# A planned order for each engine, and the sample tile's gathers ahead of the prompt tile's

## The chip, the cores and the metric

The kernel runs on one core of a Trainium2 chip. The metric is the time of one execution on the device in microseconds (us). The kernel before has a median of 1786.9 us over 3 runs.

The engines that matter here are PE (TensorE, all matrix products), DVE (VectorE), ACT (ScalarE), POOL (GpSimd, which here only issues gathers) and SP (which issues the other transfers). Each engine walks through its own list of instructions in the order in which the program wrote it, and waits on semaphores for the others.

## The reference

Two layers of a decoder run over a prompt of 256 tokens and over 8 sample tokens that share the weights. The model width is 1024. A layer, cut to what matters:

```python
proj = rmsnorm(x, norm1) @ w_in          # q, k, v, output gate, pooling input, gates
x = x + concat(mlstm(q, k, v, ...), pool(u, ...)) @ w_out
xn = rmsnorm(x, norm2)
q = (xn @ wq).reshape(T, 8, 2, 128)      # 8 heads, two half queries each
s = einsum('thcd,chkd->thck', q, keys)   # 128 keys for each half
sv, si = top_k(s, 16)                    # the best 16 of each half
cand = sv[:, :, 0, :, None] + sv[:, :, 1, None, :]
top, sel = top_k(cand, 16)               # the best 16 pairs of a head
gate = softmax(top)
act = gelu(einsum('td,thkd->thk', xn, u_tab[eidx]))
x = x + einsum('thk,thkd->td', gate * act, v_tab[eidx])
x = x + sigmoid(x @ w_gate) * (p @ w_ple)
```

Each token thus chooses 8 x 16 = 128 of 16,384 experts, and reads a row of 1024 numbers from each of the tables u and v for every one of them. After the second layer a last rmsnorm gives the outputs. The final states of the mixer are outputs too.

## The kernel before

**Tiles and passes.** Three tiles go through two layers: A and B are the two halves of the prompt (128 tokens each, one token to a partition), S is the sample tile (8 tokens, each spread over 16 partitions, its lanes). Tiles 0, 1, 2 are A, B, S in the first layer, and 3, 4, 5 in the second. Four passes share the dense weights: `PASS_TILES = [[0], [1, 2], [3], [4, 5]]`, that is A, then B with S, then A, then B with S.

**Dense weights.** SP loads them in pieces of 1 MB ("halves", tile `wring`, L1316 in the code) into a ring of three; PE multiplies with them on L889 (tiles A, B) and L886 (S). A half is free when the pass's last tile has used it.

**Experts.** The rows of u and v lie side by side, so one gather (POOL, an indirect DMA, L1399) fetches 128 rows of 8 KB, 1 MB in all, into one of `RING = 8` slots of the tile `rows`. There are 528 of them: 64 for each of two parts of each A and B tile, 8 for each S tile. A gather waits for its index (`turn_index` or, for S, `turn_s`, both written by DVE on L2047 and L2059) and for its slot. Behind it come, for each gather:

- `dots` on DVE (`take_dots`, L2068): the product of the u rows with the tile's normalised input, which PE has broadcast into the PSUM tile `shown` (step `show`, L1177 for A and B, L1182 for S);
- `dots` on ACT (`dots_weights`): gelu (L1582), the gate (L1587), and the folding weights `weighted` (L1591 for S, L1593 for A and B);
- `vals` on PE (L1202 for A and B, L1198 for S): the weighted sum of the v rows into the PSUM tile `acc`. Its end frees the slot, and gather n + 8 may be issued.

After the last gather of a part a `place` step takes `acc` to x (ACT L1604, PE L1212, DVE L2080; for S only DVE L2074).

**Stages.** Everything else is a "stage" step. In front of the experts: `turn`, `norm`, `gates`, `project`, the mixer, `mix`, then the ranking (`query` L889, `turn_pq` L1087, `match` L1098, `rank` on DVE L1921 to L1955, `lists`, `pairs`, `best` on DVE L1921 to L2011, `soften` L2024 to L2035, `choose` L2042, `turn_index`, `turn_prob`, `turn_s`). The ranking goes two heads at a time; the first two heads of pass 0 go singly. `turn` on DVE is L1662. Behind the experts: `turn3` (PE L865, ACT L1611), `gate` (PE L889, L886 against four halves; ACT sigmoid L1619), `embed` (PE L1239 for A and B, L1235 for S, from the tile `emb`; DVE L2098, L2099), `apply` (DVE L2087, L2088), and at the end the last norm (ACT L1414 and L1419, DVE L1696). While the gathers of pass p run, the kernel does the back of pass p-1 and the front of pass p+1.

**What sets the order.** `make_schedule` (L568) makes one common list, `SCHEDULE`. `woven` merges two lists: the gathers' steps of a pass from `groups_of(p)` (dots n, then vals n-1), and the stage steps. At each turn it takes the head of one of them, by a small model of the clock of each engine (`Clocks`). A step is appended whole, with all its engines. PE, ACT, DVE and SP then all walk through that same list, each picking its own instructions out of it:

```python
for e in SCHEDULE:
    if e[0] in do:
        do[e[0]](*e[1:])
```

So if step X stands ahead of step Y in the list, X stands ahead of Y on every engine. Within a pass the gathers of B stand ahead of those of S (`gathers`, L259).

Of the kernel before, what the change touches and what calls it, by code (L numbers as in the profile page):

```python
# [42 lines left out]
RING = 8  # L43
# [3 lines left out]
WRING = 3  # L47
BANKS = 5
# [224 lines left out]
def groups_of(p):  # L273

    out, behind = [], None

    def summed():
        out.append(("vals", *behind))
        if behind[2] + 1 == EACH[KIND[behind[0]]]:
            out.append(("place", *behind[:2]))  # L280

    for g in GATHERS:
        if g[0] not in PASS_TILES[p]:
            continue
        if g[2] == 0:
            out.append(("show", *g[:2]))
        out.append(("dots", *g))
        if behind:
            summed()
        behind = g  # L290
    summed()
    return out
# [4 lines left out]


def ready_for(group, placed):

    kind, t = group[:2]
    if kind == "show":
        return ("norm", t, "turn2") in placed
    if kind in ("dots", "vals") and KIND[t] == "S":
        return ("turn_s", t) in placed
    if kind in ("dots", "vals"):
        head = head_of_gather(t, group[3])
        stage = "turn_prob"
        return any(e[:2] == (stage, t) and e[2] <= head < e[3] for e in placed)
    return True  # L310
# [16 lines left out]
    "final": (("ACT", 1.7),), "apply": (("DVE", 1.4),), "show": (("PE", 1.8),), "dots": (("DVE", 1.31), ("ACT", 1.0)),  # L327
    "vals": (("PE", 0.9),), "place": (("ACT", 0.7), ("PE", 1.8), ("DVE", 1.3))}
# [24 lines left out]
PATIENCE = 0.3  # L353
MARGIN = 8.0
HOLD = 0
URGENT, URGENT_IDLE, PACE = 8, 0.5, 0.8
RANKING = ("rank", "sources", "lists", "pairs", "best", "soften", "choose", "turn_index", "turn_prob")
ROW, HALF_LOAD, ISSUE, FLIGHT, SIGNAL = 2.5, 2.5, 1.0, 3.0, 0.1

# [4 lines left out]
class Clocks:  # L364

    def __init__(self):
        self.at = {"PE": 0.0, "ACT": 0.0, "DVE": 0.0}
        self.done, self.halves, self.half_free = {}, [], []
        self.banks = [0.0] * BANKS
        self.landed, self.freed = [], {}  # L370
        self.pool = self.dma = 0.0

    def issue(self):

        while len(self.landed) < len(GATHERS):
            n = len(self.landed)
            ready = self.known(n)
            slot = self.freed.get(n - RING, None if n >= RING else 0.0)
            if ready is None:
                return "index"  # L380
            if slot is None:
                return "slot"
# [3 lines left out]
        return None  # L386

    def known(self, n):

        t, part, i = GATHERS[n]  # L390
        return self.done.get(("turn_s", t) if KIND[t] == "S" else ("turn_index", t, head_of_gather(t, i)))

    def indices_left(self):

        n = len(self.landed)
        known = n
        while known < len(GATHERS):
            if self.known(known) is None:
                break
            known += 1  # L400
        return known - n

    def first(self, e):

        stage, t = e[0], tile_of(e)
        ready = max([self.done.get((n, t), 0.0) for n in NEEDS.get(stage, ())], default=0.0)
        if stage == "turn" and t >= 3:
            ready = self.done["embed", t - 3]
        if stage == "values" and KIND[t] == "B":
            ready = max(ready, self.done["state", t - 1])  # L410
        if stage in ("project", "mix", "query", "gate", "embed"):
            n = self.halves.index(half_key(e)) if half_key(e) in self.halves else len(self.halves)
            if half_key(e) != APART:
                ready = max(ready, self.half_free[n - WRING][1] if n >= WRING else 2.0 * HALF_LOAD)
        if stage == "dots":
            n = PLACE[e[1:]]
            if n >= len(self.landed):
                return None
            ready = max(ready, self.landed[n])
        if stage == "vals":  # L420
            ready = max(ready, self.done[("dots", *e[1:])])
        return ready

    def steps(self, e):

        stage, small = e[0], KIND[tile_of(e)] == "S"
        out = SMALL[stage] if small and stage in SMALL else STEPS[stage]
        if stage in ("project", "query", "gate", "mix") and e[{"gate": 3}.get(stage, 3)] == 0:
            out = out[:1]
        if stage == "query" and e[1] == 0 and e[2] in (0, FIRST):  # L430
            out = tuple((engine, us / 2) for engine, us in out)
        if stage == "norm" and e[2] == "turn2":
            out = out[:-1] + (("DVE", 2.9 if small else 1.7),)
        if stage == "match" and small and e[2] < 3:
            out = ()
        if stage == "values" and KIND[e[1]] == "B":
            out = (("PE", 1.2), ("ACT", 1.6)) + out
        if stage == "rank":
            out = (("DVE", 0.4 + 1.2 * (e[3] - e[2])),)
# [1808 lines left out]
```

How the kernel before makes its waits and increments, by code:

```python
        def emptied(eng, *name):  # L827
            b, n = use[name]
            eng.wait_ge(bank_free[b], n + 1)
# [3 lines left out]
            def opened(*name):  # L834
                b, n = len(uses) % BANKS, len(uses) // BANKS
                uses.append(name)
                use[name] = (b, n)
                if n:
                    pe.wait_ge(bank_free[b], n)
                return banks[b]
# [4 lines left out]
            def half(e):  # L846
                n = HALF_OF[e]
                if e == APART:
                    pe.wait_ge(last_half_in, 16)
                    return last_half
                pe.wait_ge(half_in[n % WRING], 16 * (n // WRING + 1))
                return wring[:, n % WRING]
# [45 lines left out]
            def turn(t):  # L899
                if t == 0:
                    pe.wait_ge(x_in, 16)
                    pe.wait_ge(ident_in, 16)
                if t == 1:
                    pe.wait_ge(x_rest_in, 32)
                if t >= 3:
                    pe.wait_ge(x_gated, t - 2)
                turn_rows("turn", t)
# [1 line left out]
            def norm(t, stage):  # L909
                if KIND[t] != "S":
                    return
                pe.wait_ge(squared, 2 * layer_of(t) + ("turn", "turn2", "final").index(stage) + 1)
                ps = opened("norm", t, stage)
                closed(pe.matmul(ps[:, 0:1], const("lane_sum"), squares[:, :], start=True, stop=True), "norm", t, stage)
# [21 lines left out]
            def cumulate(t):  # L936
                if t == 0:
                    pe.wait_ge(consts_in, 16)
                pe.wait_ge(lf_ready, t + 1)
```

## Time and profile before

| | |
|---|---|
| median of 3 runs (lowest to highest) | 1786.9 us (1786.53 to 1787.43) |
| the profiled execution's own time | 1792.79 us |
| span of its trace | 1790.6 us |
| granted TensorE clock, mean | 0.824 |
| busy share PE, DVE, ACT, POOL | 76%, 55%, 39%, 28% |
| moved by DMA | 687.26 MB, 384 GB/s over the span |
| gathers (q0) | 553.68 MB |
| 40 slices of the DMA, busy tenths | 7697699999989999999999799999999989999992 |

The last row is the one to read first: each digit is a fortieth of the span (44.8 us), and a 9 is a slice in which the 16 DMA engines were busy for 90% of the time or more. The clock is the share of full speed (2.4 GHz) that PE was granted.

### The profile page before, as it was taken

What the parts mean: (1) busy time and instruction counts of PE and PEld (TensorE: products, weight loads), DVE (VectorE), ACT (ScalarE), POOL (GpSimd) and SP (SyncE); (2) the same over time, 40 slices, a digit from 0 to 9 for tenths busy, and PEclk for the clock granted to TensorE, in tenths of its full rate; (3) what the DMA queues carried; (4) which work ended last, traced back from release to release, by engine and by line L of the source; (5) the groups of instructions that cost most, each with busy time, mean ns of one, the idle gap of its engine ahead of it and who ended that gap; (6) DMA issues with size and microseconds to landing.
All of it is one profiled execution on the core that took longest, in us unless ns stands there. A gap on an engine that the chain in (4) does not pass through costs nothing. (4 is left out here: it accounts for less than half of the span.)

```text
span 1790.6 us, 19308 instructions
## 1 busy us (share of the span) xinstructions
PE 1364.3 (76%) x6310; PEld 501.9 (28%) x6310; DVE 992.0 (55%) x2540; ACT 692.9 (39%) x1965; POOL 498.0 (28%) x532
## 2 busy tenths in 40 slices
PE   7967689788948879757767897898756677777766
PEld 3523134333413333211113433443311211111113
DVE  1373754756883455875443436668874344555443
ACT  2234435334433453333332645343343333333334
POOL 0031232232222223224332222222333133333330
PEclk9968599889979989986668898899877865676678
DMA  7697699999989999999999799999999989999992
GB/s 309 239 375 306 244 426 428 378 399 426 424 349 377 426 427 417 427 387 392 427 426 422 284 418 421 377 422 416 410 349 427 378 342 427 427 427 427 427 427 116
DMA packets 96737, 687.26 MB, mean 384 GB/s; under 512 B 11104, under 2 KB 12640, under 8 KB 14318
## 3 DMA queue, kind: packets, MB, share of 16 engines
q0 software_dynamic: 76032, 553.68, 74.8%
q1 hardware_dynamic: 20606, 132.36, 18.3%
q8 instruction: 50, 0.82, 0.2%
q14 instruction: 49, 0.40, 0.1%
HBM read 679.87 MB, written 6.59 MB: 383 GB/s over the span
## 5 line engine op out<-in xcount | busy, mean ns | idle before, releaser
L1202 PE MATMUL acc<-rows,weighted 128*64 128x512 f32 x2048 | 699.5, 789 | 268.6 <-ACT weighted L1593 257.2
L2068 DVE SCALAR_TENSOR_TENSOR rows<-rows,shown 128x1024 f32<-128x1024 f32 x528 | 632.7, 1220 | 381.5 <-DMA rows<-in_uv,index_B 249.5
L1399 POOL DMA_INDIRECT rows<-in_uv,index_A x256 | 242.4, 947 | 722.6 <-PE acc L1202 585.7
L889 PE MATMUL bank<-wring,turned 128*128 128x512 f32 (+1 forms) x840 | 385.5, 607 | 8.7 <-DMA wring<-in_w 7.7
L1399 POOL DMA_INDIRECT rows<-in_uv,index_B x256 | 240.4, 939 | 496.6 <-PE acc L1202 474.4
L1202 PEld LDWEIGHTS acc<-rows,weighted 128*64 128x64 f32 x2048 | 134.6, 162 | 731.1 <-ACT weighted L1593 619.7
L889 PEld LDWEIGHTS bank<-wring,turned 128*128 128x128 f32 x840 | 157.7, 196 | 207.6 <-issue 197.3
L1582 ACT ACTIVATE dots_B<-dots_B 128x1 f32<-128x1 f32 x256 | 51.6, 202 | 359.8 <-DVE rows L2068 354.6
L1582 ACT ACTIVATE dots_A<-dots_A 128x1 f32<-128x1 f32 x256 | 51.3, 200 | 267.5 <-DVE rows L2068 253.9
L1593 ACT ACTIVATE weighted<-consts,dots_A 128x64 f32<-128x64 f32 x256 | 89.0, 348 | 8.4
L1593 ACT ACTIVATE weighted<-consts,dots_B 128x64 f32<-128x64 f32 x256 | 89.0, 348 | 8.4
L1587 ACT ACTIVATE dots_A<-dots_A,share_A 128x1 f32<-128x1 f32 x256 | 75.3, 294 | 8.3
L1587 ACT ACTIVATE dots_B<-dots_B,share_B 128x1 f32<-128x1 f32 x256 | 75.3, 294 | 8.3
L1582 ACT ACT_TABLE_LOAD x41 | 52.6, 1283 | 49.1 <-DVE rows L2068 48.8
L886 PE MATMUL bank<-wring,turned_s 128*32 128x128 f32 x1632 | 56.1, 280 | 0.5 <-issue 0.5
L886 PEld LDWEIGHTS bank<-wring,turned_s 128*32 128x32 f32 x1632 | 43.0, 112 | 36.5 <-issue 36.3
L2068 DVE DVE_READ_ACCUMULATOR rows<-rows,shown 128x1 f32 x528 | 43.5, 82 | 0.0
L1212 PE MATMUL bank<-summed,consts 128*64 128x512 f32 x32 | 18.7, 714 | 13.6 <-ACT summed L1604 13.6
L1534 ACT ACTIVATE qk<-bank,inv 128x512 f32<-128x512 f32 (+1 forms) x17 | 11.2, 656 | 39.9 <-PE bank L889 39.8
L1239 PE MATMUL bank<-wring,emb 128*128 128x512 f32 x32 | 16.7, 669 | 11.3 <-issue 11.3
L1198 PE MATMUL acc<-rows,weighted 128*32 128x256 f32 x128 | 13.1, 511 | 16.0 <-ACT weighted L1591 15.8
L1921 DVE MAX8 top<-scratch 128x8 f32<-128x128 f32 x66 | 14.6, 281 | 18.5 <-ACT scratch L1553 17.8
(312 smaller groups left out, 999.6 us busy)
## 6 DMA issues: line engine op xcount, KB each, us to landing
wring<-in_w SPq DMA_DIRECT2D x107, 1024.0 KB
out_sample<-scratch SPq DMA_DIRECT2D x2, 2128.5 KB, 11.9
scratch<-in_c_s SPq DMA_DIRECT2D x2, 2064.0 KB, 16.0
rows<-in_uv,index_A POOLq DMA_INDIRECT x256
rows<-in_uv,index_B POOLq DMA_INDIRECT x256
keys<-in_keys SPq DMA_DIRECT2D x2, 1024.0 KB
gain<-in_gain SPq DMA_DIRECT2D x3, 640.0 KB
consts<-in_consts SPq DMA_DIRECT2D x1, 1243.0 KB, 11.9
```

Source lines behind the costliest of these rows:

```text
L886: ins = pe.matmul(ps[lane_group(g), 0:P], turned["S"][:, 4 * h + c, :], w[:, c, g * P:(g + 1) * P], start=first, stop=end, skip_group_chec ...
L889: ins = pe.matmul(ps[:, part], turned["A"][:, 4 * h + c, :], w[:, c, part], start=first, stop=end, skip_group_check=True)
L1198: ins = pe.matmul(acc[lane_group(g), 0:HALF], weighted[:, n % STATS, 0:LANE], by_lane[:, :, g, :], start=first, stop=end, skip_group_check ...
L1202: ins = pe.matmul(acc[c * 64:(c + 1) * 64, :], weighted[:, n % STATS, :], row[:, c * BLOCK:(c + 1) * BLOCK], start=first, stop=end, skip_g ...
L1212: closed(pe.matmul(ps[part * 64:(part + 1) * 64, :], const("ident")[:, c * 64:(c + 1) * 64], summed[:, :], start=True, stop=True), "place" ...
L1239: ins = pe.matmul(ps[:, :], emb[:, c, 0:P], w[:, 2 * j + c, :], start=(c == 0), stop=(c == 1))
L1399: pool.indirect_dma_start(out=rows[:, n % RING, :], out_offset=None, in_=a["uv"], in_offset=bass.IndirectOffsetOnAxis(ap=index[kind][:, pa ...
L1582: after(act.activation(of_row, of_row, ACT.Gelu_apprx_tanh))
L1587: after(act.activation(of_row, of_row, ACT.Copy, scale=share[kind][:, part, i:i + 1]))
L1593: ins = act.activation(weighted[:, n % STATS, :], const("fold"), ACT.Copy, scale=of_row)
L1921: highest = [marked(dve.max(values[:, 0:half], src)) for values, _, src in lists]
L2068: dve.scalar_tensor_tensor(u, u, 1.0, shown[:, :, :], ALU.mult, ALU.mult, accum_out=dots[kind][:, part, i:i + 1]).then_inc(u_used, 1)
```

## The change

Each tile's gathers still come in the same number, with the same instructions on every engine. Three things are different.

1. `gathers` walks a pass's tiles in reverse, so in passes 1 and 3 S's 8 gathers stand ahead of B's 128.
2. The common list is no longer what the engines walk through. A `Planner` places single steps on single engines: the gathers' dots and vals are two lines of their own, the stages others. Of the heads that can begin within 0.2 us of the soonest it takes the one with the lowest rank. Ranking steps come first when one of the next 8 gathers has no index yet; dots and vals come ahead of the stages when less than `RUNWAY` = 7 us of transfers are issued and not done; then the stages; then dots and vals.
3. PE, ACT and DVE walk `ORDER["PE"]`, `ORDER["ACT"]`, `ORDER["DVE"]`. The sorted `SCHEDULE` still orders SP's transfers.

```diff
 def gathers():
-    return [(t, part, i) for p in range(4) for t in PASS_TILES[p] for part in range(PARTS[KIND[t]]) for i in range(EACH[KIND[t]])]
+    return [(t, part, i) for p in range(4) for t in PASS_TILES[p][::-1] for part in range(PARTS[KIND[t]]) for i in range(EACH[KIND[t]])]
...
-    "final": (("ACT", 1.7),), "apply": (("DVE", 1.4),), "show": (("PE", 1.8),), "dots": (("DVE", 1.31), ("ACT", 1.0)),
-    "vals": (("PE", 0.9),), "place": (("ACT", 0.7), ("PE", 1.8), ("DVE", 1.3))}
+    "final": (("ACT", 1.7),), "apply": (("DVE", 1.4),), "show": (("PE", 1.8),), "dots": (("DVE", 1.25), ("ACT", 0.9)),
+    "vals": (("PE", 1.1),), "place": (("ACT", 0.7), ("PE", 1.8), ("DVE", 1.3))}
...
+ROW, ALONE, SHARED, ISSUE, FLIGHT, SIGNAL, TABLE = 2.47, 3.5, 5.0, 1.25, 2.7, 0.1, 1.3
+AHEAD, RUNWAY = 8, 7.0
...
+    def rank_of(self, line, e, short, dry):
+
+        if line is self.ranked:
+            return 0 if short else 3
+        if e[0] in ("dots", "vals", "show", "place"):
+            return 1 if dry else 3 if e[0] in ("show", "place") else 4
+        return 2
+
+    def plan(self):
+
+        while True:
+            self.issue()
+            short, best = self.short_of_heads(), None
+            now = min(self.at.values())
+            for engine in self.at:
+                dry = self.dma - self.at[engine] < RUNWAY
+                found = []
+                for line in self.lines:
+                    head = line.head(engine)
+                    at = head and self.ready(*head)
+                    if at is not None:
+                        found.append((max(at, self.at[engine]), self.rank_of(line, head[0], short, dry), line, head))
+                if not found:
+                    continue
+                soonest = min(f[0] for f in found)
+                first = min((f for f in found if f[0] <= soonest + 0.2), key=lambda f: f[1])
+                if best is None or first[0] < best[0]:
+                    best = (first[0], engine, first[2], first[3])
...
-    out, clocks = [], Clocks()
-    woven([], first[:ready], clocks, out)
-    woven(groups_of(0), first[ready:], clocks, out, alone, others)
-    woven(groups_of(1), stage_back(0) + stage_front(2), clocks, out)
-    woven(groups_of(2), stage_back(1) + stage_front(3), clocks, out)
-    woven(groups_of(3), stage_back(2) + stage_back(3), clocks, out)
-    return out
+    lines = [Line([e for e in early if e not in silent])]
+    lines += [Line([e for e in rest if e not in silent and e[0] not in RANKING] + alone, lines[:1]),
+              Line([e for e in rest if e[0] in RANKING], lines[:1])]
+    ranked = lines[-1]
+    for part in (others, third, fourth, closing):
+        lines.append(Line([e for e in part if e not in silent], tuple(lines[1:])))
+    lines += [Line(dots_line()), Line(vals_line())]
...
+    return sorted(entries, key=lambda e: planner.begun[e]), planner.order, planner
...
-            for e in SCHEDULE:
+            for e in ORDER["PE"]:
```

(The last edit stands three times, for PE, ACT and DVE.) The new program's lines stand 57 later than those of the old: L1202 there is L1259 here, L2068 is L2125.

**Place 1: PE in pass 0, where the first query begins.** `turned` is the transposed input, L865 the transposition, L889 the query, L1087 and L1098 its keys, L1144 the index and the gate going out, and L1177 the broadcast `show` of A's first part. Before:

```order
L865 MATMUL bank<-consts,x_a 128x128 x8
L889 MATMUL bank<-wring,turned 128x256 x8
L1087 MATMUL bank<-consts,qk 128x128 x2
L1098 MATMUL bank<-keys,q_t 128x128 x2
...
L1144 MATMUL bank<-chosen,consts 64x8 x4
L1144 MATMUL bank<-prob,consts 64x8 x4
L1177 MATMUL shown<-xn_a,consts 64x512 x4
```

The change:

```order
L922 MATMUL bank<-consts,x_a 128x128 x8
L1234 MATMUL shown<-xn_a,consts 64x512 x4
L946 MATMUL bank<-wring,turned 128x256 x8
L1144 MATMUL bank<-consts,qk 128x128 x2
L1155 MATMUL bank<-keys,q_t 128x128 x2
...
L1201 MATMUL bank<-chosen,consts 64x8 x4
L1201 MATMUL bank<-prob,consts 64x8 x4
```

The broadcast, which reads `xn_a`, stood behind the first head's gate and now stands ahead of the first query.

**Place 2: DVE in pass 0, where tile B's first transposition (`turn`, L1662) meets the ranking of heads 2 to 5.** L2068 is the dots, L1672 and L1673 the root's inverse, L1705 and L1709 the gates. Before:

```order
L2047 CAST index_A<-bank 128x2x16
L2068 SCALAR_TENSOR_TENSOR rows,dots_A<-rows,shown 128x1024
L1789 COPY state<-bank 128x258 x2
L1798 COPY den<-state 1x1
L2068 SCALAR_TENSOR_TENSOR rows,dots_A<-rows,shown 128x1024 x7
L1662 TENSOR_TENSOR turned<-bank,cols 128x512 x2
L1662 TENSOR_TENSOR turned_s<-bank,cols 128x256
L1672 RECIPROCAL inv<-r_root 128x1
L1673 TENSOR_SCALAR inv<-inv 128x1
```

The change:

```order
L1719 TENSOR_TENSOR turned<-bank,cols 128x512 x2
L2104 CAST index_A<-bank 128x2x16
L2081 COPY base<-best 128x2
L2082 TENSOR_TENSOR best<-best,base 128x32
L1719 TENSOR_TENSOR turned_s<-bank,cols 128x256
L2125 SCALAR_TENSOR_TENSOR rows,dots_A<-rows,shown 128x1024
L1729 RECIPROCAL inv<-r_root 128x1
L1730 TENSOR_SCALAR inv<-inv 128x1
L2125 SCALAR_TENSOR_TENSOR rows,dots_A<-rows,shown 128x1024
```

Seven dots in a row ahead of the transposition became single dots between the small steps, and the transposition stands ahead of the index.

**Place 3: PE at the end of pass 2 (A's back half) and SP's transfers there.** L1212 is `place`, L865 `turn3`, L889 the gate, L1239 and L1235 the two tiles' `embed`. PE before:

```order
L1212 MATMUL bank<-summed,consts 64x512 x2
L1177 MATMUL shown<-xn_b,consts 64x512 x4
L865 MATMUL bank<-consts,x_a 128x128 x8
L889 MATMUL bank<-wring,turned 128x512 x16
L1239 MATMUL bank<-wring,emb 128x512 x4
L1202 MATMUL acc<-rows,weighted 64x512 x4
L1239 MATMUL bank<-wring,emb 128x512 x4
L1235 MATMUL bank<-wring,emb 32x128 x16
```

PE with the change:

```order
L1269 MATMUL bank<-summed,consts 64x512 x2
L1255 MATMUL acc<-rows,weighted 32x256 x12
L922 MATMUL bank<-consts,x_a 128x128 x8
L1255 MATMUL acc<-rows,weighted 32x256 x4
L946 MATMUL bank<-wring,turned 128x512 x16
L1234 MATMUL shown<-xn_b,consts 64x512 x4
L1255 MATMUL acc<-rows,weighted 32x256 x4
L1296 MATMUL bank<-wring,emb 128x512 x4
L1255 MATMUL acc<-rows,weighted 32x256 x12
L1296 MATMUL bank<-wring,emb 128x512 x4
```

SP before:

```order
L1316 DMA wring<-in_w 128x2048 [waits bank_full4]
L1382 DMA out_y<-x_a 128x1024 [waits x_final]
L1370 DMA emb<-in_emb 128x2x160 [waits bank_full4]
L1316 DMA wring<-in_w 128x2048 [waits bank_full3]
L1303 DMA scratch<-in_w 128x2048 [waits samples_stored,index_ready]
```

SP with the change:

```order
L1373 DMA wring<-in_w 128x2048 [waits bank_full4]
L1427 DMA emb<-in_emb 128x2x160 [waits bank_full4]
L1373 DMA wring<-in_w 128x2048 [waits bank_full3]
L1439 DMA out_y<-x_a 128x1024 [waits x_final]
L1360 DMA scratch<-in_w 128x2048 [waits samples_stored,index_ready]
```

On PE all 32 products of S's eight gathers (4 for each) stand between `place` and the second `embed`, 12 of them between the two embeds, where 4 of B's (two gathers) stood; on SP the store of A's output stands behind the load of `emb`.

## Rows read from the trace of the kernel before

**Rows 1.** Busy time by stretch: us, PE, PEld, DVE, ACT, POOL, PEclk, DMA share, GB/s
```profile
0.00:95.00 95.00, 80.42 (x264) 43.31 (x264) 25.74 (x99) 23.38 (x37) 0.40 (x5) 0.98 0.72 270
95.00:230.00 135.00, 90.51 (x428) 37.77 (x430) 85.00 (x298) 60.30 (x149) 37.77 (x40) 0.71 0.81 318
230.00:975.00 745.00, 580.28 (x2696) 217.58 (x2698) 448.53 (x1178) 294.44 (x844) 218.89 (x233) 0.86 0.99 409
975.00:1040.00 65.00, 60.38 (x481) 27.81 (x473) 22.23 (x45) 32.43 (x73) 12.42 (x13) 0.89 0.82 319
1040.00:1405.00 365.00, 285.29 (x1549) 114.12 (x1550) 233.27 (x630) 145.16 (x420) 108.53 (x115) 0.86 0.99 406
1405.00:1450.00 45.00, 31.06 (x116) 12.08 (x114) 13.68 (x23) 17.20 (x43) 8.50 (x9) 0.89 0.75 293
1450.00:1756.00 306.00, 217.94 (x584) 39.36 (x585) 153.26 (x250) 105.45 (x368) 111.53 (x120) 0.67 1.01 427
1756.00:1790.60 34.60, 18.39 (x205) 9.84 (x203) 10.27 (x21) 14.50 (x32) 0.00 (x0) 0.78 0.07 27
```

**Rows 2.** The costliest groups: the issues of A's gathers, busy, mean ns, idle and releaser
```profile
L1399 POOL DMA_INDIRECT rows<-in_uv,index_A x256 | 242.4, 947 | 722.6 <-PE acc L1202 585.7
```

**Rows 3.** Timeline of PE, DVE and POOL at the first gathers: start, us, [idle before <-releaser]
```profile
75.22 3.48 PE L889 MATMUL bank<-wring,turned 128*128 128x256 f32 x15
76.47 1.28 DVE L1686 SCALAR_TENSOR_TENSOR xn_a<-x_a,inv,gain 128x1024 f32<-128x1024 f32 x1
97.99 3.66 PE L1177 MATMUL shown<-xn_a,consts 128*64 128x512 f32 x8
94.81 1.07 POOL L1399 DMA_INDIRECT rows<-in_uv,index_A  x1 [94.36 <-DVE index_A L2047]
```

**Rows 4.** Timeline of DVE, 162 to 203 us
```profile
162.73 1.42 DVE L1662 TENSOR_TENSOR turned<-bank,cols 128x512 f32<-128x512 f32 x2 [13.33 <-PE bank L865]
175.89 0.19 DVE L2034 TENSOR_REDUCE shares<-best 128x2 f32<-128x32 f32 x1 [4.31 <-ACT best L1575]
202.91 0.18 DVE L2034 TENSOR_REDUCE shares<-best 128x2 f32<-128x32 f32 x1 [5.71 <-ACT best L1575]
```

**Rows 5.** Busy time of two stretches with ranking (columns as in rows 1)
```profile
505.00:545.00 40.00, 22.56 (x88) 7.25 (x88) 33.72 (x112) 17.86 (x51) 11.53 (x13) 0.69 0.82 313
1285.00:1335.00 50.00, 26.14 (x98) 8.02 (x100) 38.44 (x126) 20.52 (x60) 16.14 (x17) 0.70 0.89 342
```

**Rows 6.** Timeline of POOL and PE at the end of pass 1
```profile
995.79 1.19 POOL L1399 DMA_INDIRECT rows<-in_uv,index_A  x1 [29.18 <-PE acc L1202]
1018.35 1.94 PE L1202 MATMUL acc<-rows,weighted 128*64 128x512 f32 x8
```

**Rows 7.** Timeline of SP's queue and PE at the end of pass 2
```profile
1430.47 0.76 SPq L1370 DMA_DIRECT2D emb<-in_emb  x1
1433.48 5.66 PE L1239 MATMUL bank<-wring,emb 128*128 128x512 f32 x8 [11.33 <-issue]
```

**Rows 8.** Timeline of PE, DVE and ACT in the last 55 us
```profile
1736.02 1.98 PE L1202 MATMUL acc<-rows,weighted 128*64 128x512 f32 x4 [0.48 <-ACT weighted L1593]
1736.26 1.22 DVE L2068 SCALAR_TENSOR_TENSOR rows<-rows,shown 128x1024 f32<-128x1024 f32 x1 [1.24 <-DMA rows<-in_uv,index_B]
1738.49 1.08 PE L1202 MATMUL acc<-rows,weighted 128*64 128x512 f32 x4 [0.49 <-ACT weighted L1593]
1741.97 1.08 PE L1202 MATMUL acc<-rows,weighted 128*64 128x512 f32 x4
1766.74 1.04 ACT L1414 ACTIVATE xn_b<-x_b 128x1024 f32<-128x1024 f32 x1
1767.89 1.28 ACT L1419 ACT_TABLE_LOAD   x1
1769.18 0.29 ACT L1419 ACTIVATE r_root<-r_in,consts 128x1 f32<-128x1 f32 x1
1778.88 0.38 ACT L1611 ACTIVATE turned_s<-bank 128x256 f32<-128x256 f32 x1 [2.56 <-PE bank L865]
```

More of the change, by code:

```diff
@@ new lines, with __init__, head @@
+class Line:
+    def __init__(self, entries, after=()):
+        self.entries, self.after = entries, after
+        self.left = {engine: [(e, i) for e in entries for i, step in enumerate(steps_of(e)) if step[0] == engine] for engine in ("PE", "ACT", "DVE")}
+        for queue in self.left.values():
+            queue.reverse()
+    def head(self, engine):
+        if any(line.left[engine] for line in self.after) or not self.left[engine]:
+            return None
+        return self.left[engine][-1]
@@ L376, in issue @@
             n = len(self.landed)
[L377 to L382, printed above, removed]
+            ready = self.known(n, "turn_index")
+            slot = self.finish_of(("vals", *GATHERS[n - RING])) if n >= RING else 0.0
+            if ready is None or slot is None:
+                return
             self.pool = max(self.pool, ready, slot) + ISSUE
@@ L385, in issue, with short_of_heads @@
             self.landed.append(self.dma)
[L386 to L393, printed above, removed]
-        n = len(self.landed)
[L396 to L403, printed above, removed]
-        stage, t = e[0], tile_of(e)
[L406 to L414, printed above, removed]
+    def short_of_heads(self):
+        n = len(self.landed)
+        return any(self.known(k, "turn_prob") is None for k in range(n, min(len(GATHERS), n + AHEAD)))
@@ L415, in first, with start_of @@
+    def start_of(self, e):
+        stage, t = e[0], tile_of(e)
+        waits = [self.finish_of(n) for n in self.needs.get(e, ())]
+        if stage == "show":
+            nth = PARTS_IN_ORDER.index(e[1:])
+            waits.append(self.finish_of(("norm", t, "turn2")))
+            if nth:
+                waits.append(self.ended.get((("dots", *PARTS_IN_ORDER[nth - 1], EACH[KIND[PARTS_IN_ORDER[nth - 1][0]]] - 1), 0)))
         if stage == "dots":
             n = PLACE[e[1:]]
-            if n >= len(self.landed):
-                return None
@@ L419, in first @@
-            ready = max(ready, self.landed[n])
+            waits += [self.landed[n] if n < len(self.landed) else None, self.finish_of(("show", *e[1:3])), self.known(n, "turn_prob")]
         if stage == "vals":
[L421 to L439, printed above, removed]
-        if stage == "best":
-            out = (("DVE", 1.0 + 2.5 * (e[3] - e[2])),)
-        return out
```

334 lines of the change are left out of this document (189 added, 145 removed).

## The prediction

> **What bounds the kernel now.** I read the stretches first. From 1450 to 1756 us the DMA engines run without a gap at 427 GB/s [rows 1]; that is the pace at which a gather of 1 MB takes about 2.47 us. The whole execution moves 687.26 MB, which at that pace would take 1609.5 us of the span of 1790.6. So 181 us are time in which the DMA engines carried too little, and the kernel is bound by its transfers wherever it is not in such a hole. The length of a stretch times (1 - GB/s / 427) shows where the holes are [rows 1]: 34.9 us before the first gather (0 to 95), 34.5 in 95 to 230, 31.4 in 230 to 975, 16.4 at the end of pass 1 (975 to 1040), 17.9 in 1040 to 1405, 14.1 at the end of pass 2 (1405 to 1450), 0 in the plateau, 32.4 in the tail. The four in the middle and the end of pass 1 and 2 make 114 us; only these can be won by a better order. What makes them is seen in the group of the gathers' issues: of 722.6 us that POOL sat idle before A's gathers, 585.7 ended when a vals on PE freed a slot [rows 2]. In the plateau such a wait is harmless, because eight gathers are under way. In a hole it means that no vals came for longer than eight gathers last, about 20 us.
>
> **The head: +5 us.** The first gather is issued at 94.81 [rows 3], and everything behind it is late by what it is late. Before, the first query begins on PE at 75.22, while DVE makes `xn_a` from 76.47 to 77.75 [rows 3]. The change puts the broadcast of `xn_a` ahead of that query, so PE waits 2.5 us for it and then spends on the broadcast between 2 us and the 3.66 us that it takes at 97.99 at half clock [rows 3]. The DMA has nothing to do meanwhile that could be done earlier. That gives 4.6 to 6.2 us; I take 5. Only if the query's 256-column products end up waiting for weights anyway would it be less, and then 3.
>
> **95 to 230 us: -10.** DVE waits 13.33 us for B's transposition, behind seven dots of its own list and with the dots of landed gathers queued behind it, and 4.31 and 5.71 us for ACT's exponentials of the ranking [rows 4]: 23.3 us in which dots could run, since one common list puts the same neighbours on every engine. The change spreads single dots between these small steps. Not all is won: the transposition now stands ahead of an index cast, and ACT's gelu and exponential need different tables. By the stretch's own DVE load, 85.0 of 135 us [rows 1], there is room for all of the 23; I take under half, since the ranking's chain of PE, ACT and DVE steps is as long as before and the first heads feed eight gathers at a time. Ends: -23 and +5 (the transposition late, with the index behind it).
>
> **The ranking in the middle (230 to 975 and 1040 to 1405): -19 of 49.3.** In two such stretches DVE is busy for 33.7 of 40 and 38.4 of 50 us [rows 5] while 10.7 and 10.0 us of transfers are lost. If DVE were never idle there, 6.3 and 11.6 us would come off, that is most of one hole and all of the other: about 60% of what is lost, were every idle moment usable. I take 40%. Ends: -34, and +10 where ranking steps are packed tighter than before.
>
> **End of pass 1: -11 of 16.4.** PE does eight gate pieces, two tiles' embed and a broadcast without one vals, and POOL waits 29.18 us until 995.79 [rows 6]; then come 22 us in which few vals run until the next pair at 1018.35 [rows 6]. With the change three single vals stand inside that block and six behind it (one vals is 2 rows of the order's products), and S's eight gathers are long done. Each vals gives the DMA 2.47 us. Three inside and an earlier start of the rest fill two thirds of 16.4. Ends: -16 and 0.
>
> **End of pass 2: -11 of 14.1.** SP issues the load of `emb` at 1430.47, directly behind the store of `x_a`, which waits for A's last norm; PE waits 11.33 us for it before B's embed [rows 7], and the vals behind that embed wait too. The changed SP list has the load first, and the slots of three S gathers are freed between the two embeds. The 11.33 us go, save for what else the vals wait for; 11 of 14.1 is my value. Ends: -14 and 0.
>
> **The tail: +6.** Before, S is last: B's last part is through long before the final landing at about 1756, and 34.6 us follow [rows 1]. Now B's last gather is the last landing, and all of B's back half comes behind it. From a landing (dots at 1736.26) to the end of its vals at 1739.57 are 3.3 us; from B's last vals (ends 1743.05) to the square of the last norm at 1766.74 are 23.7; square, table and root take to 1769.47, 2.7 [rows 8]. Only then does ACT take S's transposed input, and from there to the end of the span it is 11.7 us (1778.88 to 1790.6) [rows 8]. The sum is 41.4; some 1 us falls away with S's dots that stood between B's steps. 40.5 against 34.6 is +6. Ends: +3 and +12 (PE at half clock in the gate products).
>
> ACT's table loads stand on that path three times, sigmoid, root and sigmoid again. The row shows 1.28 us for one, and the next instruction begins 0.01 us behind it (1767.89 + 1.28, then 1769.18) [rows 8], so nothing is added to the spans above. The Trainium skill, "ScalarE: Activation LUTs", section "What ACT_TABLE_LOAD costs", gives 1283 ns for the load and some 1380 ns for a drain on top. The load agrees with the trace, the drain does not show in it, and the measurement decides; by the page the tail would be about 4 us longer and the sum 1751 by an estimate.
>
> **The sum.** +5 - 10 - 19 - 11 - 11 + 6 = -40. The profiled execution took 1792.79 us for its span of 1790.6, and is 5.9 above the median of 1786.9; the holes are those of any run, so I set the difference against the median: **1747 us**. What costs nothing: the number of instructions is the same, and the dense weights come in the same order.
>
> **Rivals.**
>
> A, the plan holds throughout. Of the 114 us in the middle only 30 are left, the ranking's DVE peaks and the pass ends: -84 + 11 = -73, **1714 us**. For it: POOL, DVE and ACT have much idle time in each hole [rows 1], and the planner lets each engine move on alone. Against: its durations are constants, while a vals takes 1.08 or 1.98 us with the clock [rows 8].
>
> B, the idle time only moves. Ranking steps have low rank until one of the next eight gathers lacks its index, then the highest; they are then packed into fewer gathers' time. DVE would be full there, and the dots would starve. Only the two pass ends are won: -22 + 5 + 6 = -11, **1776 us**. For it: DVE is at 84% in a ranking stretch already [rows 5].
>
> C, slower: too thin a runway. Dots and vals come ahead of stages only when under 7 us of transfers are left. From a landing to a freed slot takes 3.3 us [rows 8], the issue 0.95 [rows 2], and the planner itself reckons 2.7 until the data flow: 7.0, with no reserve. A dense step of about 3.7 us that PE takes up a moment before (an embed took 5.66 [rows 7]), or a vals at half clock, 0.9 us longer [rows 8], then leaves the DMA empty. There are 107 dense pieces; with a gap at some 40 of them of 1.5 us this costs 60, and the sum becomes +20: **1807 us**. It decides from 1.0 us per gap. Against: where before the rows show a hole, it came from blocks without any vals, and such blocks get shorter.
>
> D, the orders differ but the waits stay: what was late on one engine waits for the same partner on the other, and head and tail are as before. **1787 us**.
>
> **Chances.** Forecast 0.56, A 0.14, B 0.10, C 0.14, D 0.06. A measurement of this kernel can tell about 0.2%, 3.6 us, from no change. The forecast, A and B are faster by more: 0.80; D within: 0.06; C slower: 0.14. The forecast alone spans 1727 to 1768 by half of its terms' ends. The range from 1713 to 1792 holds it, B and D, about half of A, and little of C: 0.18 is left out.
>
> **What would show it.** In the changed profile: the first gather at about 100 us; DVE's wait before the transposition of B under 5 us; GB/s over 360 in the stretches at the ends of passes 1 and 2, and no wait of PE for `emb`; the ranking stretches at over 370 GB/s; a tail of about 40 us from the last landing, with S's transposed input behind B's root. The prediction is wrong if gaps of 1 to 2 us stand at many dense pieces on a DMA that is otherwise full (C), if DVE is full through the ranking and the DMA is not (B), or if the middle loses under 40 us (A).

## The result, and the profile after

The change takes a median of 1778.14 us (1776.28 to 1780.82, 4 runs) against 1787.16 us for the kernel before beside it: a ratio of 0.9949, with an interval of 0.9932 to 0.9966. That is 9 us faster, where 40 were forecast. The profiled execution has a span of 1778.6 us, 12.0 less than before [rows 1].

To see where the time went, both traces are cut at the same points of the work and not at the same times: at the issue of gathers 0, 36, 252, 288, 396, 420 and 527 (the last). These are the stretches of before, in time per engine; the first number behind the window is its length, the last two are DMA share and GB/s:

```profile
0.00:94.80 94.80, 80.42 (x264) 43.31 (x264) 25.61 (x99) 23.38 (x37) 0.20 (x4) 0.98 0.72 270
94.80:225.50 130.70, 86.01 (x380) 35.67 (x382) 82.72 (x294) 58.12 (x141) 34.38 (x36) 0.70 0.80 314
225.50:919.50 694.00, 545.74 (x2520) 208.17 (x2516) 424.88 (x1137) 279.03 (x792) 203.75 (x216) 0.88 0.98 408
919.50:1056.20 136.70, 115.62 (x808) 46.63 (x809) 55.33 (x102) 55.17 (x147) 33.99 (x37) 0.84 0.92 376
1056.20:1387.10 330.90, 256.11 (x1403) 102.56 (x1401) 219.82 (x606) 135.68 (x394) 101.94 (x108) 0.86 0.99 404
1387.10:1479.40 92.30, 64.61 (x196) 19.39 (x196) 34.66 (x58) 31.52 (x91) 22.64 (x24) 0.77 0.88 361
1479.40:1743.30 263.90, 187.04 (x504) 31.66 (x504) 132.61 (x216) 90.15 (x320) 100.21 (x107) 0.66 1.01 427
1743.30:1790.60 47.30, 28.71 (x240) 14.48 (x240) 16.33 (x33) 19.81 (x45) 0.94 (x1) 0.84 0.32 133
```

And those of the change:

```profile
0.00:100.40 100.40, 84.64 (x272) 44.80 (x272) 25.64 (x99) 23.38 (x37) 0.22 (x5) 0.97 0.68 255
100.40:218.70 118.30, 104.52 (x703) 50.17 (x704) 85.03 (x301) 65.00 (x153) 34.23 (x36) 0.93 0.99 404
218.70:908.50 689.80, 533.85 (x2283) 196.07 (x2281) 425.62 (x1131) 267.13 (x779) 204.56 (x217) 0.83 0.98 401
908.50:1031.20 122.70, 105.91 (x660) 39.32 (x660) 58.34 (x104) 59.03 (x156) 33.68 (x36) 0.86 1.00 414
1031.20:1367.00 335.80, 263.57 (x1466) 105.56 (x1454) 218.13 (x603) 133.20 (x387) 101.72 (x109) 0.84 0.99 401
1367.00:1455.10 88.10, 58.96 (x292) 20.69 (x292) 35.06 (x57) 33.54 (x92) 22.42 (x24) 0.81 0.90 374
1455.10:1718.50 263.40, 185.95 (x440) 29.67 (x440) 132.70 (x216) 90.55 (x322) 100.24 (x108) 0.66 1.01 427
1718.50:1778.60 60.10, 42.35 (x208) 17.73 (x208) 16.33 (x30) 17.71 (x42) 0.90 (x1) 0.70 0.26 109
```

With the prediction's own measure, length times (1 - GB/s / 427), the us of transfers lost are:

| stretch (gathers) | before | change | difference | forecast |
|---|---|---|---|---|
| head (to 0) | 34.9 | 40.4 | +5.5 | +5 |
| 0 to 36 | 34.6 | 6.4 | -28.2 | -10 |
| 36 to 252 and 288 to 396, with the ranking | 48.7 | 62.4 | +13.7 | -19 |
| 252 to 288, end of pass 1 | 16.3 | 3.7 | -12.6 | -11 |
| 396 to 420, end of pass 2 | 14.3 | 10.9 | -3.4 | -11 |
| from the last issue, tail | 32.6 | 44.8 | +12.2 | +6 |

The differences sum to -12.8, close to the -12.0 of the two spans. Single entries are less sure than that: in the six traces of planned orders with a `RUNWAY` of 7 and eight slots (this one and five of the runs below), the first 36 gathers lose between 5.2 and 12.8 us, and the long stretches with the ranking between 62.4 and 71.3. All of them lie above the 48.7 of before. So much was won, in the first 36 gathers more than thought, and most of it was given back: in the long stretches between, and in the tail.

The head went as forecast. PE and POOL at the first query and the first gather, which answer to [rows 3]:

```profile
77.25 2.43 PE L1234 MATMUL shown<-xn_a,consts 128*64 128x512 f32 x8 [2.71 <-DVE xn_a L1743]
100.38 1.07 POOL L1456 DMA_INDIRECT rows<-in_uv,index_A  x1 [99.93 <-DVE index_A L2104]
```

PE waits 2.71 us for `xn_a` and spends 2.43 on the broadcast; the first gather is 5.6 us later than at 94.81 [rows 3].

At the end of pass 2, SP's queue and PE, which answer to [rows 7]:

```profile
1407.71 0.55 SPq L1427 DMA_DIRECT2D emb<-in_emb  x1
1421.02 6.55 PE L1296 MATMUL bank<-wring,emb 128*128 128x512 f32 x8 [12.28 <-issue]
```

The load of `emb` is indeed no longer behind the store. Yet PE still waits 12.28 us before the second embed, and it seems for the load itself, though the profile names no releaser: the load is issued at 1407.71, and PE begins at 1421.02, 13.3 us later. Before, PE began 3.0 us after the issue [rows 7], but then hardly anything was left ahead of it: in these 3 us the DMA engines moved 0.7 MB (230 GB/s), about the store of A's output and this load. In the change they carry 403 GB/s between issue and begin.

The tail, on DVE, PE and ACT, which answers to [rows 8]:

```profile
1733.95 1.22 DVE L2125 SCALAR_TENSOR_TENSOR rows<-rows,shown 128x1024 f32<-128x1024 f32 x1 [1.20 <-DMA rows<-in_uv,index_B]
1738.86 3.68 PE L1269 MATMUL bank<-summed,consts 128*64 128x512 f32 x4 [0.70 <-ACT summed L1661]
1745.32 11.71 PE L946 MATMUL bank<-wring,turned 128*128 128x512 f32 x24
1762.75 1.06 ACT L1471 ACTIVATE xn_b<-x_b 128x1024 f32<-128x1024 f32 x1 [1.60 <-DVE x_b L2145]
1765.21 0.29 ACT L1476 ACTIVATE r_root<-r_in,consts 128x1 f32<-128x1 f32 x1
1765.54 0.39 ACT L1668 ACTIVATE turned_s<-bank 128x256 f32<-128x256 f32 x1
```

The last landing is at 1733.95; to the end of the span are 44.7 us, against 40.5 forecast and 34.6 before. S's transposed input stands right behind B's root, as the order said. The path is the one that was added up; what was short is PE's time on it. `place` takes 3.68 us here, and the granted clock behind the last issue is 0.70, against 0.84 before. The same `place` before:

```profile
1744.78 1.93 PE L1212 MATMUL bank<-summed,consts 128*64 128x512 f32 x4 [1.73 <-ACT summed L1604]
```

There PE had B's gate pieces and S's vals to do while S's last gathers landed, at a granted clock of 1.00 (1743.3 to 1756.0); here it comes straight from the single vals of the plateau, at 0.66, and `place` itself runs at 0.50 (1738.8 to 1742.5).

In the long stretches POOL waits again and again for a vals, as here beside the ranking of pass 3's tiles. Behind POOL's rows stand some of ACT and PE from about the same time, and the busy time of 5 us of it (columns as in the stretches above):

```profile
1226.69 0.94 POOL L1456 DMA_INDIRECT rows<-in_uv,index_A  x1 [11.56 <-PE acc L1259]
1232.22 0.94 POOL L1456 DMA_INDIRECT rows<-in_uv,index_A  x1 [4.60 <-PE acc L1259]
1237.87 0.94 POOL L1456 DMA_INDIRECT rows<-in_uv,index_A  x1 [4.71 <-PE acc L1259]
...
1216.57 0.35 ACT L1650 ACTIVATE weighted<-consts,dots_A 128x64 f32<-128x64 f32 x1
1227.33 3.60 PE L946 MATMUL bank<-wring,turned 128*128 128x512 f32 x8
1230.86 1.08 PE L1259 MATMUL acc<-rows,weighted 128*64 128x512 f32 x4
1232.88 3.70 PE L946 MATMUL bank<-wring,turned 128*128 128x512 f32 x8
1236.51 1.08 PE L1259 MATMUL acc<-rows,weighted 128*64 128x512 f32 x4
...
1230.00:1235.00 5.00, 5.00 (x44) 2.17 (x43) 4.96 (x24) 0.50 (x2) 0.94 (x1) 1.00 0.58 182
```

A gather lasts 2.47 us, so one vals in 5 us lets the store of issued gathers shrink. The vals at 1230.86 had its weights since 1216.92 (ACT L1650); PE took two more dense query pieces ahead of it, the last at 1227.33, and the DMA falls to 182 GB/s. Most of the loss lies in such small pieces: cut into slices of 5 us, the long stretches have some thirty that lose 0.7 to 3 us each, and one that loses 4.7 (753.7 to 758.7, with DVE busy for 4.8 of 5 us). Long waits did not go away: POOL's longest in these stretches is 32.03 us (until 604.98), against 24.91 before. It is cheap, since the DMA carried other transfers meanwhile: gathers 128 to 160 lose 4.6 us, against 3.0 before. PE and DVE both read full in the slice shown, so a rival has to be ruled out by experiment.

### The profile page after: what moved, and what is told of

Same layout as the page of the kernel before. It is cut to its first block and busy times, and to the rows that moved or that the text cites. A ratio compares the mean times of both kernels' runs of the same rounds, so it can differ in the third digit from the quotient of the medians.

```text
span 1778.6 us, 19300 instructions
## 1 busy us (share of the span) xinstructions
PE 1379.7 (78%) x6310; PEld 504.0 (28%) x6310; DVE 996.9 (56%) x2540; ACT 689.5 (39%) x1963; POOL 498.0 (28%) x532
## 5 line engine op out<-in xcount | busy, mean ns | idle before, releaser
L2125 DVE SCALAR_TENSOR_TENSOR rows<-rows,shown 128x1024 f32<-128x1024 f32 x528 | 638.7, 1221 | 597.6 <-DMA rows<-in_uv,index_B 306.6
L1259 PE MATMUL acc<-rows,weighted 128*64 128x512 f32 x2048 | 713.5, 801 | 245.0 <-ACT weighted L1650 235.1
L946 PE MATMUL bank<-wring,turned 128*128 128x512 f32 (+1 forms) x840 | 391.5, 615 | 16.1 <-DMA wring<-in_w 15.8
L1259 PEld LDWEIGHTS acc<-rows,weighted 128*64 128x64 f32 x2048 | 134.5, 163 | 738.6 <-ACT weighted L1650 622.7
L1650 ACT ACTIVATE weighted<-consts,dots_A 128x64 f32<-128x64 f32 x256 | 89.0, 348 | 8.4
L1650 ACT ACTIVATE weighted<-consts,dots_B 128x64 f32<-128x64 f32 x256 | 89.0, 348 | 8.4
L2125 DVE DVE_READ_ACCUMULATOR rows<-rows,shown 128x1 f32 x528 | 43.6, 83 | 0.0
L1201 PE MATMUL bank<-chosen,consts 128*64 128x16 f32 (+2 forms) x64 | 4.1, 252 | 30.5 <-DVE chosen L2068 30.5
L2061 DVE TENSOR_TENSOR scratch<-consts,best_f 128x320 f32<-128x320 f32 (+5 forms) x38 | 24.1, 676 | 0.8 <-DVE best_f L2054 0.2
```

Source lines behind the costliest of these rows:

```text
L946: ins = pe.matmul(ps[:, part], turned["A"][:, 4 * h + c, :], w[:, c, part], start=first, stop=end, skip_group_check=True)
L1259: ins = pe.matmul(acc[c * 64:(c + 1) * 64, :], weighted[:, n % STATS, :], row[:, c * BLOCK:(c + 1) * BLOCK], start=first, stop=end, skip_g ...
L1650: ins = act.activation(weighted[:, n % STATS, :], const("fold"), ACT.Copy, scale=of_row)
L2061: equal = marked(dve.tensor_tensor(hot, place[:, :, :, 0:width].to_broadcast([m, n, half, width]), sought[:, :, k, :].to_broadcast([m, n, ...
L2125: dve.scalar_tensor_tensor(u, u, 1.0, shown[:, :, :], ALU.mult, ALU.mult, accum_out=dots[kind][:, part, i:i + 1]).then_inc(u_used, 1)
```

## The experiments

The theory from this profile: (1) the planner wins what a planner can win, but its `RUNWAY` of 7 us lets the eight gathers in flight run down to three before dots and vals go ahead of stages, which is what the long stretches pay; (2) S first pays for itself in the tail and wins nothing; (3) the early broadcast costs its 5 us; (4) `emb` is late by its own flight. The rival: PE and DVE are simply full in these stretches, and no order helps. The time of the kernel before on each run's chip is given with it, since its medians differ by a few us (1787.16 to 1791.38).

**The two parts of the change, each alone.** Planned orders with S's gathers last:

```diff
-    ... for t in PASS_TILES[p][::-1] for part in range(PARTS[KIND[t]]) ...
+    ... for t in PASS_TILES[p] for part in range(PARTS[KIND[t]]) ...
```

> Planned orders alone: the gathers of S stand behind those of B again, in both passes with two tiles. Theory (the planned orders win about 30 us in the middle, and S first costs some 10 in the tail, since all of B's back half comes behind the last landing at 44.7 us from the end instead of 34.1): the tail falls to about 35 us and the time to about 1768. Rival (S first is what fills the end of passes 1 and 2): the stretch at the end of pass 1 falls back to some 320 GB/s, and the time stays within 4 us of 1778 or goes above it.

Measured: 1763.38 us against 1790.45, a ratio of 0.9829 (0.9788 to 0.987). Its tail:

```profile
1723.70:1764.30 40.60, 27.54 (x240) 14.40 (x240) 16.63 (x33) 17.48 (x43) 0.94 (x1) 0.94 0.33 139
```

From the last issue to the end are 40.6 us in place of 60.1, at a clock of 0.94; from the last landing (1737.25) they are 27.0, where about 35 were expected. The end of pass 1 did not get worse: 1.4 us lost there. The rival, that S first is what fills the pass ends, falls.

The other part alone is the kernel before with the reverse edit, S's gathers first in the common list.

> The common list of before, with S's gathers ahead of B's as the only edit. Theory (the gain of the change is the planned orders'): a tail of about 45 us and nothing won elsewhere, about 1797. Rival (S first brings the gain at the pass ends): 1775 to 1783, with the ends of passes 1 and 2 at over 360 GB/s.

Measured: 1804.04 us against 1790.45, a ratio of 1.0068 (1.0051 to 1.0086), a little above the theory's figure. Its tail is as long as the change's:

```profile
1742.30:1801.90 59.60, 42.05 (x208) 17.63 (x208) 16.33 (x30) 17.39 (x41) 0.92 (x1) 0.70 0.25 106
```

Behind the last issue 59.6 us against 47.3 before, and nothing won in front of it. So S first costs some 12 to 14 us in the old list and some 20 under the planned orders, and the planned orders alone win some 27 to 31 (by the medians and by the ratio).

**`emb` of the last pass in a buffer of its own**, loaded beside that of pass 2:

```diff
+        emb_last = sb("emb_last", P, 2, P + LANE)
...
-                if e == ("embed", LAST) or e[0] == "gate" and e[1] != LAST and ...
+                if e[0] == "gate" and e[1] != LAST and ...
...
+                    if p == 2:
+                        sp.dma_start(emb_last[:, :, :], a["emb"][DEPTH - 1, :, :, P:P + P + LANE]).then_inc(emb_last_in, 16)
```

> The change, but the last pass's emb has a buffer and a semaphore of its own and is loaded early, beside that of pass 2. Theory (the 12.28 us that PE waits before the second embed are the flight of this load, issued at 1407.71 behind gathers already in the DMA engines): the wait goes, the hole at 1420 to 1430 us with it, and the time falls by 8 to 11 us, to about 1768. Rival (other work is late there next, such as the weight piece of that embed): the wait stays under another name and the time within 3 us of 1778.

Measured: 1777.31 us against 1790.45, 0.9927 (0.9903 to 0.9951). The second embed, and the stretch from gather 396 to 420:

```profile
1405.83 3.70 PE L1301 MATMUL bank<-wring,emb_last 128*128 128x512 f32 x8
...
1366.00:1443.80 77.80, 59.08 (x292) 19.13 (x292) 35.05 (x56) 32.72 (x88) 23.35 (x24) 0.82 1.01 426
```

PE does not wait, and the hole is gone: 77.8 us at 426 GB/s in place of 88.1 at 374. So the wait was the load's flight. The time fell less than the 8 to 11 us expected: against the change's 0.9949 and 0.9959 (below) it is 0.2 to 0.3%, with intervals that overlap, and single runs lie between 1768.86 and 1782.49. How much of the hole's 10 us reaches the end is not shown; the rival's time came out, though not its cause, for PE's wait is gone and not renamed.

**S's back half ahead of B's** in the last pass's stage line:

```diff
-        for t in tiles:
+        for t in tiles[::-1]:
             out += [("turn3", t)] + [("gate", p, j, h, t) for j in range(2) for h in range(2)]
```

> The change, but in the last pass S's whole back half (turn3, gate, apply, last norm) stands ahead of B's in the stages' line, so it runs while B's gathers land. Theory (the tail grew since S's back half waits behind B's square and root, 11 us from S's transposed input to the end): the tail falls from 44.7 to about 34 and the time to 1767 or 1768. Rival (B's half alone, at half clock, sets the end): under 4 us are won.

Measured: 1774.74 us against 1790.45, 0.9893 (0.9862 to 0.9924), 0.6 to 0.7% under the change's ratios, which is the 10 us expected. Behind the last issue:

```profile
1724.80:1776.20 51.40, 34.16 (x76) 9.86 (x76) 14.43 (x25) 13.75 (x34) 0.91 (x1) 0.71 0.30 127
```

51.4 us in place of 60.1, and 34.8 from the last landing (1741.43) in place of 44.7, as the theory had it. So some 9 of the tail's extra us were S behind B's root; B's own back half, which no gather covers any more and which runs at a clock of 0.71, is what remains.

**The change once more**, on the chip of the three runs that follow.

> The change as it is, beside the three that follow, so that they are compared on one chip. Every theory: the same as before, a ratio of about 0.995 to the kernel before, within 0.4%.

Measured: 1783.49 us against 1789.98, 0.9959 (0.9937 to 0.9981). Ten runs lie between 1776.57 and 1792.76. Its trace, of the slowest of them, loses 12.8 us in the first 36 gathers and 69.6 in the long stretches.

**The runway**, 14 us in place of 7:

```diff
-AHEAD, RUNWAY = 8, 7.0
+AHEAD, RUNWAY = 8, 14.0
```

> The change with RUNWAY 14.0 in place of 7.0, so dots and vals come ahead of the stages when less than 14 us of transfers are left. Theory (the ranking and front stretches, gathers 36 to 200 and 288 to 360, lose 61 us of transfers now against 34 before, since the planner lets the eight gathers in flight run down to three before it serves them): these stretches fall back to about 35 us lost, and the time falls by 15 to 25 us against the change of this batch. Rival (PE and DVE are full there, so the order of their work moves nothing): within 4 us of the change.

Measured: 1745.34 us against 1789.98, 0.975 (0.9722 to 0.9778), 38 us under the change of this batch and more than expected. Its stretches behind the head:

```profile
97.00:204.80 107.80, 79.77 (x412) 35.34 (x414) 86.13 (x300) 59.08 (x144) 34.44 (x37) 0.81 1.00 409
204.80:894.90 690.10, 545.37 (x2576) 209.90 (x2572) 423.03 (x1132) 279.71 (x793) 204.33 (x216) 0.86 0.98 406
894.90:994.30 99.40, 79.58 (x376) 23.85 (x376) 50.28 (x82) 40.57 (x121) 33.81 (x36) 0.83 1.01 427
994.30:1343.70 349.40, 282.29 (x1746) 122.21 (x1746) 228.06 (x629) 156.66 (x429) 102.48 (x109) 0.87 1.00 414
1343.70:1412.80 69.10, 51.55 (x286) 20.04 (x284) 31.81 (x53) 31.39 (x84) 22.60 (x25) 0.89 1.01 426
```

The long stretches lose 33.9 and 10.6 in place of 42.0 and 20.4, and both pass ends lose nothing, the one with the late `emb` included: PE still waits 8.16 us there, until 13.9 us behind the load's issue, but enough gathers are issued meanwhile. The 33.9 hold a wait of another kind:

```profile
497.97 0.94 POOL L1456 DMA_INDIRECT rows<-in_uv,index_A  x1 [0.30 <-PE acc L1259]
519.90 0.94 POOL L1456 DMA_INDIRECT rows<-in_uv,index_S  x1 [20.99 <-DVE index_S L2116]
```

With pass 0's gathers done sooner, POOL stands 20.99 us before S's first gather, whose index is not there yet: S is ranked behind all of B's heads, and S first asks for it first.

**The runway the other way**, 4 us:

> The change with RUNWAY 4.0 in place of 7.0. Theory of the thin runway: the other direction, the same stretches lose 15 us more or over, and the time grows by as much. Rival (PE and DVE are full there): within 4 us of the change.

Measured: 1831.62 us against 1789.98, 1.0221 (1.0189 to 1.0254), 48 us above the change. The two long stretches:

```profile
231.60:930.50 698.90, 528.53 (x2176) 187.25 (x2176) 422.50 (x1105) 260.09 (x768) 206.20 (x216) 0.81 0.95 394
...
1066.00:1421.30 355.30, 267.20 (x1375) 103.90 (x1364) 215.66 (x595) 127.90 (x378) 102.36 (x109) 0.80 0.91 370
```

They lose 54.0 and 47.4, together 101 against 62 to 71. With one number, 4, 7 and 14, the same kernel takes 2.2% more than before, 0.4% less and 2.5% less. The rival, that PE and DVE are full there, falls.

The number lives in the planner's own model of time, and that model does not see what it is worth. The clock that the planner keeps while it makes the orders (`Planner.at` in the kernel) ends at 1762, 1702 and 1692 us with 4, 7 and 14; the spans of the traces are 1829.5, 1778.6 and 1741.5. From 7 to 14 the model promises 10 us, and the chip gives 37. That the deeper reserve pays for what the model's constants get wrong is likely, and was not tested by itself.

**The broadcast back in its place:**

```diff
+_pe = ORDER["PE"]
+_pe.remove(("show", 0, 0))
+_pe.insert(1 + _pe.index(("turn_prob", 0, 0, 1)), ("show", 0, 0))
```

> The change, but on PE the first broadcast (show of A's first part in pass 0) stands behind the first head's gate again, as before; nothing else is moved. Theory (the query waits for that broadcast's input, so the first gather is 5.6 us late and everything behind it): the first gather is issued at 94 to 95 us, and the time is 4 to 6 us lower than the change's. Rival (the next stretch takes it up, since PE and DVE are full there): the first gather is earlier, the time within 2 us of the change.

Measured: 1779.70 us against 1789.98, 0.9938 (0.9913 to 0.9962), 3.8 us under the change, in intervals that overlap. The first gather:

```profile
93.03 1.08 POOL L1459 DMA_INDIRECT rows<-in_uv,index_A  x1 [92.58 <-DVE index_A L2107]
```

It is issued 7 us sooner than the change's 100.38, of which a part is scatter: over all kept traces the first gather is issued at 97.0 to 100.4 us with the broadcast ahead of the query, and at 91.8 to 94.8 with it behind, some 5 us apart in the mean. That the head won this is shown; how much reaches the end is only likely by this run.

**All three together**: a runway of 13 us, S last in both passes, the broadcast back.

> The change with RUNWAY 13.0, S's gathers behind B's in both passes, and the first broadcast behind the first head's gate. Theory (three prices that add: with the deep runway and S first POOL waited 20.99 us for S's index and the DMA lost 18 us there; S first costs 19 us in the tail with planned orders; the early broadcast costs 4 to 6): 1745 less 17, 19 and 4 gives about 1705, with a tail of 41 us from the last issue and over 400 GB/s in all stretches between. Rival (the prices overlap: S's ranking is needed anyway before the stages of the next pass): about 1720.

Measured: 1709.67 us against 1791.38, 0.9544 (0.9512 to 0.9577), where 1705 was expected. The prices add nearly in full. The same with a runway of 15:

> The same with RUNWAY 15.0. Theory (past some 13 us the reserve is deep enough, eight gathers being 19.8 us in all): within 6 us of the run with 13. Rival (the deeper the better): 5 to 15 us lower. A second rival (stages starve, the ranking comes late and POOL waits for an index): higher by over 8 us, with POOL's wait put down to an index.

Measured: 1702.58 us against 1791.38, 0.9507 (0.9476 to 0.9538): 4.9% faster than before, and 7 us under the run with 13 on the same chip, with no run of the one among those of the other. That is past the theory's 6 us and within the rival's 5 to 15: 13 us was not yet deep enough. Its stretches:

```profile
91.80:194.10 102.30, 79.41 (x410) 35.06 (x411) 82.82 (x295) 60.36 (x146) 33.97 (x37) 0.82 0.99 405
194.10:871.20 677.10, 546.40 (x2487) 208.80 (x2485) 425.51 (x1137) 281.24 (x791) 205.71 (x216) 0.86 1.00 417
871.20:971.80 100.60, 78.49 (x472) 27.25 (x472) 50.62 (x83) 40.36 (x122) 33.72 (x36) 0.81 1.01 426
971.80:1318.20 346.40, 279.99 (x1738) 121.62 (x1738) 225.35 (x627) 154.95 (x426) 102.22 (x108) 0.88 0.99 411
1318.20:1398.20 80.00, 53.88 (x196) 18.37 (x196) 34.46 (x56) 33.20 (x91) 22.49 (x25) 0.88 1.01 418
1661.80:1703.70 41.90, 28.91 (x240) 15.30 (x240) 16.70 (x33) 20.05 (x45) 0.94 (x1) 0.87 0.37 154
```

The middle loses 5.3 + 15.9 + 0.2 + 13.0 + 1.7 = 36.1 us in place of 114 before, the tail 26.8.

S first in pass 1 only, with a runway of 14 and the broadcast back:

> RUNWAY 14.0, the broadcast moved back, S first in pass 1 and last in pass 3. Theory: the tail's 19 us and the broadcast's 4 come off the 1745 of RUNWAY 14.0 alone, the wait for S's index at the start of pass 1 stays: about 1722, 14 to 20 us above the run with S last in both passes. Rival (the wait for S's index costs nothing, since other transfers fill it): equal to the run with S last in both.

Measured: 1728.75 us against 1791.38, 0.9659 (0.9624 to 0.9693), 19 us above the run with 13 and 26 above that with 15. In its trace POOL stands 21.13 us until 512.93 before S's first gather, for S's index. So S first in pass 1 costs about 20 us by this wait, once the runway is deep; in the change itself S's first gather waits for a slot and not for its index, since pass 0 is later.

**Fewer slots.** One thing was not clear: why many stretches show a DMA share of 0.98 and more, and yet 400 GB/s.

> The change with five slots for gathered rows in place of eight (RING = 5); the planner knows of it. Looked at in the last 200 us of pass 3's gathers alone, where no stage work is left and the DMA runs at 427 GB/s with eight. Theory (few gathers in flight make the DMA engines slower while they still read as busy, which is the part of the loss that stands beside a DMA share of 0.95 and more): the stretch reads a share of 0.9 or over and under 415 GB/s. Rival (such stretches are slower only through the dense pieces that run beside): 427 GB/s there as before. In front of it every theory expects a slower kernel, by tens of us.

Measured: a single execution of 1863.1 us, against 1781.03 for the kernel before. In 200 us of the last pass, where no stage work is left:

```profile
1560.00:1760.00 200.00, 137.25 (x332) 22.74 (x332) 99.06 (x161) 67.53 (x239) 74.27 (x80) 0.67 1.00 420
```

The pace is 420 (423 in the 200 us up to the last issue at 1811.8) where eight slots give 427, and the share reads 1.00. The direction is the theory's, the size is not: under 415 was expected. With one trace this is inconclusive. That the share is a poor measure of what is lost, and GB/s the better one, is seen in the stretches of the change (0.98 and 401); why stays open.

## Why the prediction was wrong

**The step that failed** is "the ranking in the middle: -19 of 49.3". These stretches lost 13.7 us more, not 19 less, a swing of 33 us, about what lies between forecast and result (31); the other terms together came out 5.5 us better than forecast. The room was there: with RUNWAY at 15 and S last they lose 28.9, which is 19.8 less than before. The forecast took it that a planner that lets each engine move alone fills the idle moments. It left to a rival, C at 0.14, that the same planner serves the gathers last while 7 us of transfers are left. C's mechanism was the one at work, with its own sum of 3.3 + 0.95 + 2.7 = 7.0 us and no reserve: a vals whose weights are there stands behind dense pieces of 3.6 to 3.7 us until the DMA runs low, and the one number of the runway, at 4, 7 and 14, moves the loss in these stretches from 101 over 62 to 71 down to 44.5. Its argument against itself, that blocks without vals get shorter, did not hold there: POOL's longest wait grew from 24.91 to 32.03 us. Its price was too high: it set 60 us on top of the forecast where these stretches cost 33, and the first 36 gathers won 18 more than thought. So the result came out near rival B's 1776, by another cause. B itself, a DVE that is full, is not what held the kernel: the same ranking work runs at 411 to 417 GB/s in the run with a runway of 15.

The reading under this term was off as well. Its two rows would give 6.3 of 10.7 and all of 10.0 us, 79% of what is lost and not 60; the 40% that were taken came from no row. And its sign, the ranking at over 370 GB/s, could not have shown the miss: the long stretches ran at 408 and 404 before and at 401 with the change.

**95 to 230 us, -10:** mis-sized, -28.2. DVE's waits for PE and ACT that the forecast named went; the longest that are left there are waits for rows to land, 4.34 us at most. In the stretch right behind, up to gather 120, some 16 us more were lost than before (24.9 against 9.1). This is no debt that must be paid: with a runway of 14 and nothing else changed, 4.5 and 8.0 us are lost in the two.

**End of pass 1, -11:** right, -12.6: two single vals stand inside the block (980.09 and 982.11) and three right behind its embed. That S's gathers were long done had no part in it: with S last only 1.4 us are lost.

**End of pass 2, -11:** wrong, -3.4. "The 11.33 us go" took the store ahead of the load for the cause. The load is ahead now, and its flight of 13.3 us behind gathers in the DMA engines took the store's place; before, the flight was 3.0 us, with hardly a gather ahead of it.

**Head, +5:** right, +5.5, and some 5 in the mean of all traces.

**Tail, +6:** mechanism right, mis-sized: 44.7 us from the last landing in place of 40.5, so +10.1 (+12.2 in the table, which counts from the last issue). The vals took 4.2 us for 3.3, the way from there to the square 24.6 for 23.7, the end behind S's transposed input 13.1 for 11.7, since PE's steps ran at the lower clock (`place` 3.68 us in place of 1.93); the 1 us taken off for S's dots was not seen. The forecast had this as its upper end. It counted three table loads on this path; the trace has a fourth, at 1772.82, which was there before too (1784.86) and so moves nothing. It is the reverse of S's gathers that made the tail, as S last gave 40.6 us from the last issue and S first 59.6 and 60.1, under either list.

## What to carry to other kernels

A scheduler that puts the bound resource's supply last, until a reserve is nearly used up, needs a reserve longer than the whole way from a decision to the next transfer: here 7.0 us, and 10.7 with a dense step of 3.7 that cannot be broken off, by an estimate from rows, and 15 was still 7 us better than 13. Try that one number first, at half and at double, and on the chip, since the planner's own clock hardly shows it. Work that ends late and has a long tail behind it must not be last: let the tile with the short tail land last. And a load that flew while hardly a gather was queued says nothing of its flight among them.

## What the runs showed of the hardware

A small load of 128 x 2 x 160 numbers took 3.0 us from its issue to its user with only a store beside it, and 13.3 to 15.2 us among gathers, in the eleven traces of planned orders that have it there. The change scatters by 16 us over ten runs of one chip (1776.57 to 1792.76) and the same program with RUNWAY at 14 by 3 us over four (1743.67 to 1746.36); that a deep reserve takes up small delays is not shown by this, for the four runs with a `RUNWAY` of 4 lie within 6 us too (1826.47 to 1832.06).
